# Sixteen zero-valued matmuls between the narrow matmuls of a latent attention's query projections

**Trace summary.** The page is one execution under the profiler, slowest core; times in us unless marked ns, Lnnn a source line. Parts: engine busy times, 40 slices in busy tenths (PEclk is TensorE's granted clock), DMA queues, the critical chain, the costliest instruction groups (busy, mean ns, idle before and its releaser), DMA issues.

```text
span 1353.9 us, 23464 instructions; the slowest of 8 cores (1325.7 to 1353.9 us)
## 1 busy us (share of the span) xinstructions
PE 1207.9 (89%) x9607; PEld 866.2 (64%) x9645; DVE 889.1 (66%) x1718; ACT 554.0 (41%) x1189; POOL 202.3 (15%) x168
## 2 busy tenths in 40 slices
PE   8998998899999997899899999999997777697875
PEld 5995866588888787676658989878642222143321
DVE  3697774497888879887358777842347653336764
ACT  3534432464556554353236555631212443203442
POOL 0550040100000145004010000000003233101231
PEclk8777799999999998899999999998899999899998
DMA  7341104699999443211259999779218999996995
GB/s 231 137 156 63 63 10 119 207 266 285 317 312 274 147 156 124 94 63 28 85 187 305 312 320 339 247 253 309 88 47 271 336 342 329 347 344 222 335 343 212
DMA packets 51994, 291.93 MB, mean 216 GB/s; under 512 B 6384, under 2 KB 6768, under 8 KB 25776
## 3 DMA queue, kind: packets, MB, share of 16 engines
q1 hardware_dynamic: 38640, 202.54, 45.6%
q0 software_dynamic: 11520, 83.89, 18.0%
q10 hardware_dynamic: 1728, 4.00, 1.2%
HBM read 290.28 MB, written 0.13 MB: 214 GB/s over the span
## 4 chain that ended last, share of the span: by engine, by line
PE 54%; DVE 18%; DMA 18%; ACT 4%; issue 4%; POOL 1%; another core or an unknown queue 1%; POOLq 0%; ACTq 0%; DVEq 0%; SPq 0%
DMA sb<-in_experts,sb 11%; PE banks L1040 9%; PE banks L1027 9%; DMA ring<-in_w 6%; PE banks L829 4%; PE banks L847 4%; DVE sb L1196 3%; PE banks L596 2%; PE banks L743 2%; PE banks L2453 2%; PE banks L2207 2%; PE banks L648 2%; PE banks L731 2%; DVE sb L1224 2%; PE banks L2169 2%
## 5 line engine op out<-in xcount | busy, mean ns | idle before, releaser
L1040 PE MATMUL banks<-ff_high,ff_hidden 128*128 128x512 f32 x512 | 171.5, 396 | 4.4 <-DVE ff_hidden L1129 4.4
L2790 DVE SCALAR_TENSOR_TENSOR sb<-sb,banks 128x1024 f32<-128x1024 f32 x80 | 97.6, 1220 | 92.9 <-DMA sb<-in_experts,sb 86.7
L1027 PE MATMUL banks<-ff_high 128*128 128x256 f32 x496 | 139.6, 281 | 1.1 <-DVE ring_r L1113 1.1
L1027 PE MATMUL banks<-hT_r,ff_high 128*128 128x256 f32 x496 | 139.0, 280 | 0.0
L1027 PE MATMUL banks<-ff_high,ring_r 128*128 128x256 f32 x496 | 138.8, 280 | 0.0
L2453 PE MATMUL banks<-sb 128*64 128x512 f32 x320 | 89.0, 635 | 54.9 <-ACT sb L2947 53.2
L1466 DVE SCALAR_TENSOR_TENSOR sb<-sb 128x1024 f32<-128x1024 f32 x112 | 132.4, 1220 | 0.0
L596 PE MATMUL banks<-mix_h,mix_w 128*128 128x256 f32 x608 | 120.7, 302 | 10.8 <-POOL ring_r L622 10.1
L1040 PEld LDWEIGHTS banks<-ff_high,ff_hidden 128*128 128x128 f32 x512 | 96.2, 188 | 26.3 <-DVE ring_r L1117 5.5
L1113 DVE TENSOR_TENSOR ring_r<-ring,ff_high 128x1024 fp32r<-128x1024 f32 x64 | 78.3, 1224 | 51.0 <-ACT ff_high L1708 50.8
L596 PEld LDWEIGHTS banks<-mix_h,mix_w 128*128 128x128 f32 x608 | 103.8, 211 | 12.3 <-POOL ring_r L622 10.6
(11 more groups left out here) (382 smaller groups left out, 2244.3 us busy)
## 6 DMA issues: line engine op xcount, KB each, us to landing
ring<-in_w SPq DMA_DIRECT2D x128, 512.0 KB, 14.2
ring<-in_w SPq DMA_DIRECT2D x52, 1024.0 KB, 6.0
sb<-in_w_mod SPq DMA_DIRECT2D x48, 1024.0 KB, 15.9
sb<-in_w SPq DMA_DIRECT2D x23, 1024.0 KB, 19.2
sb<-in_post ACTq DMA_DIRECT2D x4, 512.0 KB, 5.8
sb<-in_ln SPq DMA_DIRECT2D x16, 128.0 KB, 7.5
sb<-in_c_rows ACTq DMA_DIRECT2D x3, 512.0 KB, 9.2
sb<-in_const SPq DMA_DIRECT2D x1, 1448.0 KB, 21.0
```

The costliest lines, as they stand in the source:

```text
L1027: m = pe.matmul(ps[X.banks[u]][:, 0:S], w, h[:, kt, :], start=(kt, i) == (0, 0), stop=(kt, i) == (KT - 1, 2))
L1040: m = pe.matmul(ps[4 + 2 * tb + half][:, :], g[:, t], w, start=False, stop=False, skip_group_check=True)
L2790: v.scalar_tensor_tensor(u, u, 1.0, k.banks[:, at * BANK:(at + 2) * BANK], ALU.mult, ALU.mult, accum_out=k.raw_a[:, g:g + 1]).then_inc(k.d ...
```

**Old kernel.**

| quantity | before |
|---|---|
| median of 3 runs | 1360.35 us (1356.05 to 1365.23) |
| the profiled execution | 1356.2 us, span of its slowest core (core 2) 1353.9 us |
| spans of the eight cores | 1325.7 to 1353.9 us |
| TensorE matmul busy on core 2 | 1207.9 us, 89% |
| chain that ended last | TensorE 54%, VectorE 18%, DMA 18% |
| mean granted TensorE clock, core 2 | 0.934 of full |

**Computes.**

```python
z = h @ w_in
c_q = z[..., :Q_LORA_RANK]                      # 384
...
q = (_rmsnorm(c_q, q_norm_g) @ w_uq).reshape(b, l, MLA_HEADS, QK_NOPE_DIM + QK_ROPE_DIM)   # 8 heads, 128 + 64
q_nope, q_rope = q[..., :QK_NOPE_DIM], q[..., QK_NOPE_DIM:]
if rope is not None:
    q_rope = _apply_rope(q_rope, cos[:, None, :], sin[:, None, :])
...
y = _block_attention(q, jnp.concatenate([k, kc], axis=1), jnp.concatenate([v, vc], axis=1)) @ mla_w_o[j]
```

**Change tried.** One matmul of zeros (bf16, 128x128 by 512 columns, into bank 7) is put behind every tile of "un" but the last (seven), behind every tile of "ur" but the last (three), and, in "qa", behind every second head but the last (three for each of two halves). That makes sixteen.

```diff
+WARM_NARROW = 1
...
     b = J.give(pe, "un")
     for h in range(MH):
         m = up_query(h, b, h * T0)
+        if h < MH - 1:
+            pe_warm(k, pe, WARM_BANK, WARM_NARROW)
     m.then_inc(J.filled, 1)
     b = J.give(pe, "ur")
     for t in range(4):
         m = up_query(MH + t, b, t * T0)
+        if t < 3:
+            pe_warm(k, pe, WARM_BANK, WARM_NARROW)
     m.then_inc(J.filled, 1)
...
             if lt == h == 0:
                 release(k, m, ("mla", 5))
+            if h % 2 == 1 and h < MH - 1:
+                pe_warm(k, pe, WARM_BANK, WARM_NARROW)
         m.then_inc(J.filled, 1)
```

**Forecast.** The prediction took the stage to be bound by TensorE, with the clock falling to 0.50. It had 10.2 us saved less 3.5 paid, 6.7 net, so 1360.35 - 6.5 = 1354 us, range 1347 to 1364 us.

**Outcome.** New time over old: 0.9891, so faster.

| quantity | before | after |
|---|---|---|
| time | 1359.62 us, 4 runs (1356.05 to 1365.23) | 1343.30, 1343.92 and 1348.52 us; median with a fourth run, 1346.22 us |
| ratio to before | | 0.9891, 95% interval 0.9841 to 0.9940 |
| slowest core of the profiled execution | core 2, 1353.9 us | core 3, 1341.1 us |
| mean clock of that core | 0.934 | 0.941 |
| first up-projection to first scores, eight cores | 19.4 to 22.2 us, mean 21.0 | 16.1 us on all |

The fourth run after (1421.31 us, one die at a clock of 0.84 to 0.85) is left out of the ratio, as such runs are later too, and the first four experiments met them so often that they give durations of the stage but no ratio.

A forecast was written before the change was run, and what follows sets the result against it.

The forecast's parts named there:

- 10.2 us saved on the chain: Full clock saves 4.4 us in the up-projection, 3.3 in the second group, 0.8 in rotations, 1.7 in transposes and scores.
- The price of a fill: Each of the sixteen fills on the TensorE chain costs about 0.22 us at the full clock, 3.5 us in all.
- The saved part: Stage time saved at 2.4 GHz, 10.2 us; in it the up-projection falls from 11.99 to about 7.6 us.
- The step by which what is saved in the stage reaches the end: Cores do the stage alike and later work hangs on it, so the gain reaches the end nearly whole, 6.5 us.
- The step that failed: Whole-kernel time: 1360.35 us less the stage's 6.5 us gives 1354 us.
- the 0.995 that was forecast: Whole-kernel gain of 6.7 us net, or 0.5%; within 1% was given a chance of 0.93.
- The feared other side: One fill among six narrow records is too little, the clock still falls: 1367 us; slower by over 1% had 0.03.
- its 3.3 us: Second narrow group, with the fills holding 2.4 GHz, falls from 6.69 to 3.4 us.

The follow-up runs named there:

- the first four experiments: Changed kernel unedited, its fills at 64 columns, only the up-projection's ten, and two per place: 16.1, mean 20.9, mean 15.3 and 19.5 us to the first scores.

**Why the prediction was wrong in size: the stage gave what was forecast, and the rest came from outside it.**

**The main cause of the faster stage is the clock.** Before, the narrow matmuls of 48 columns begin at a granted clock of 1.00, and after some 3.5 us on the slowest core (4.0 to 7.1 us after the first weight load on the eight) it falls to 0.50, which is 1.2 GHz; their pace goes from 0.10 to 0.20 us for a record, and the low clock lasts into the first score matmuls. With one 512-column matmul of zeros behind every tile it stays at 1.00 (2.4 GHz) from the first up-projection to the first scores. That way took 19.4 to 22.2 us on the eight cores before and 16.1 us on every core after, and 16.1 us again on all cores of two more executions. With the same sixteen matmuls cut to 64 columns the clock fell as before and it took 19.1 to 23.4 us in two executions, with a ratio of 1.0024 (0.9958 to 1.0090) to the kernel before. So it is neither the number of instructions nor the weight loads of the fills that does it; what is left is their width.

**Saved and paid.** The prediction had 10.2 us saved on the chain and 3.5 paid, 6.7 net. On the slowest core before, the chain ran from the first up-projection at 936.53 us to the end of the first score tile:

```profile
961.28 0.86 PE banks L2325 x2
```

That is 961.28 + 0.86 - 936.53 = 25.6 us, and on the slowest after, from 930.29 us, it took 948.64 - 930.29 = 18.35 us: 7.3 us net. The price of a fill was nearly right: sixteen more of them, two at each place, took 3.4 us, 0.215 us each, though the six in the second narrow group (the sixteen matmuls that carry the queries to the latent space) cost only 0.15 us each. The saved part was sized a little low: the 72 narrow records of the up-projection took 7.3 us where 7.6 was said. Up to the sums of the first norm the mean of the cores went from 58.34 to 51.86 us, 6.5 us less (6.9 and 6.1 us in two repetitions). The step by which what is saved in the stage reaches the end held too: from the sums to the end the cores took 360.1 us in the mean before and 361.8, 360.8 and 359.8 us in the three executions after. From the first up-projection to the end the gain was 4.8, 6.2 and 6.5 us in the mean, and with the 64-column fills there was none (419.7 and 419.2 us against 418.5).

**The step that failed** is the last one, the median before minus the gain of the stage, 1360.35 - 6.5 = 1354 us, with a low end of 1347. The median after was 1346.2 us (the three runs compared: 1343.3 to 1348.5), and the ratio 0.9891 (0.9841 to 0.9940) means 14.8 us less than before, where 6.5 was forecast; a gain above 1% had been given a chance of 0.04. The subtraction took all that lies outside the stage as the same in both kernels' runs. It was not: of the 12.8 us between the slowest cores of the two profiled executions 6.2 were there before the first changed instruction ran and 6.6 came from there on. In the mean of the eight cores it was 7.2 and 4.8 us.

What makes up the part ahead of the stage is known only in part. In the mean of the cores, most of it fits the clock: six of the eight cores were granted 0.81 for 140 us in the first 185 us before, two after, and with the wide fills such a core reached the stage some 10 us later than one without (medians of 924 and 914 us, of 12 and 10 cores), so that four cores more make some 5 of the 7.2 us, an estimate. The slowest cores it does not explain: both had 140 us at 0.81 and 72 us at 0.50 ahead of the stage, and their 6.2 us came up between 659 and 936 us, with two weight transfers on the chain of the one before and none on the other. Nor does it seem to explain the timed runs. In the two changed runs that were not profiled all cores have a mean clock of 0.954 to 0.968, above the 0.941 and 0.950 of the two cores that had 140 us at 0.81 in the profiled one; they took 1348.5 and 1343.9 us. A later run of the same kernel with means of 0.933 to 0.948 took 1344.9. Why the first comparison came out larger stays open.

There is no sign that it is the change's doing: over the 64 cores of eight executions the stage is reached at 924 us with the wide fills and 925 us without, where a core was at 0.81 for 133 to 143 us, and at 953 and 954 us where for 430 to 452. And the kernel before, unchanged, was itself faster when it was measured again: 1349.6 to 1358.7 us where it had been 1356.1 to 1365.2. The changed kernel against it then had 0.9924 (0.9864 to 0.9984), which includes the 0.995 that was forecast. What the change alone is worth is best read from the stage, 6 to 7 us, 0.5%; neither ratio measures that closely.

**The feared other side** was a clock that falls in spite of the fills, at 1367 us. It did not come about on any core in three executions of the changed kernel. No row of the kernel before shows 48-column matmuls with fills among them, so it could not be excluded from there. Its price was set low: 16 x 0.43 us, where the prediction's own row at the low clock has 1.06 us for two.

**What the sum left out.** Six of the sixteen fills, those in the second narrow group, are about even: with the ten of the up-projection alone the way to the first scores was 15.3 us in the mean, 0.8 us shorter, and two of eight cores lost 2.6 and 3.3 us to a lower clock later. That group is 3.50 us long at the full clock without a fill, and started at the full clock it ended before any fall on seven cores, and just as the clock fell on the eighth. The prediction had booked its 3.3 us as saved by all the fills together, where in this execution the ten ahead of the group were enough for that.

The Trainium skill, "TensorE: Matmul & The Clock Gate", section "What's actually happening", has the array at 1.2 GHz when it has been idle and at 2.4 GHz when busy, by how busy it has been of late. The levels agree with the rows here (0.50 and 1.00), but "busy" needs care: TensorE's records filled 2.60 of 2.60 us before the fall, and 7.00 of 7.00 us at 0.50 with the 64-column fills.

**What to carry to other kernels.**

Where matmuls are so narrow that their weight loads set the pace, look at the granted clock of the stretch and not at the busy share: a wide matmul of zeros at every tile can pay for itself if the clock falls there and what follows is on the chain. Price it from rows at both clocks, and try a short group behind a full clock without any, since it may need none. For gains under 1% on eight cores, compare the stage by its own rows on all cores, and look at when each core enters it, before a difference of whole-kernel times is credited to a change.

**What the runs showed of the hardware that was not expected.**

A third level of the clock, 0.81, comes and goes ahead of the stage between executions of one and the same kernel: 0 us, about 140, 440 or 600 us of it on a core. Each further 100 us of it put the start of the stage off by about 10 us (a line through the 64 cores). Most of what then still parts the cores goes with the low clock: they are at 0.50 for 48 to 85 us ahead of the stage, and each of these us goes with 0.65 us of delay (a fit of both to the 64 cores, which leaves a spread of 3 us in place of 5.5). Cores 4 and 5 of the execution before met 0.81 a second time, for 115 and 99 us from 1226 us on. The level comes for pairs of cores, 0 and 1, 2 and 3, 4 and 5, 6 and 7, in all eight executions: in the one after, cores 2 and 3 read a mean of 0.77 from 20 to 150 us, and 0 and 1, 0.93 and 0.92. The Trainium skill, "TensorE: Matmul & The Clock Gate", section "Seeing it yourself", describes a limiter that takes a whole die to 13/16 of the clock once three of its cores run dense matmuls. The level agrees (13/16 is 0.81), but here half a die was held to it while the other half was not, so in this case the measurement decides: it goes by pairs.
